# Second mixture of experts in couples of experts, with its weight places refilled in another order

## What was changed

Two experts are now taken together. Their 64 rows each stand side by side, one expert on each column half of the array, and each product runs over 512 columns. The sums over the two experts' rows are one product over 128 rows. Rows of a couple come in one transfer of 128 full rows, issued by ScalarE; before, GpSimd issued two of half rows for each expert. The blocks come in the order of the couples (gate, up, out; in each the first halves of both experts, then the second halves), and a half's places come free after that half's products (`half_used`). The blocks 19 to 22 refill the places of the first couple's gate, and only block 23 (`LATE`) takes the tokens' tile. The selection of the first couple's rows is made in one step of VectorE. The diff, cut to its core:

```diff
@@ -570,13 +571,18 @@
         stream.append("last")
 
 
-        steps_of = [("gate", 0), ("up", 0)]
-        for e in range(1, EXPERTS):
-            steps_of += [("gate", e), ("out", e - 1), ("up", e)]
-        steps_of.append(("out", EXPERTS - 1))
-        BLOCKS = [(kind, e, half) for kind, e in steps_of for half in range(2)]
+        BLOCKS = []
+        for e in range(0, EXPERTS, 2):
+            BLOCKS += [(kind, e + i, half) for kind in ("gate", "up", "out") for half in range(2) for i in range(2)]
         INDEX = {b: i for i, b in enumerate(BLOCKS)}
         EARLY = 6
+        LATE = PLACES - 1 + 4
+
+        def block_before(i):
+
+            if i < PLACES - 1 or i == LATE:
+                return None
+            return i - PLACES + (i < LATE)
 
         def pieces(a):
 
...
@@ -599,9 +605,10 @@
             first_slot.append(n)
             if e == "last":
                 extra_level = [0] * EXTRA
-                blocks = []
+                blocks, place = [], []
                 for i in range(len(BLOCKS)):
-                    q, r = i % PLACES, (n + i % PLACES - BEFORE) % RING
+                    place.append(min(i, PLACES - 1) if block_before(i) is None else place[block_before(i)])
+                    q, r = place[i], (n + place[i] - BEFORE) % RING
                     if q >= BEFORE:
                         q = q - RING if q >= BEFORE + RING else EXTRA
                     if q < EXTRA:
...
 
 
         TOKEN_BLOCKS = (2, 3, 0, 1)
-        BEHIND_UP = {4: (0, 1)}
-        BEHIND_GATE = {3: (2, 3)}
-        BEHIND_LAST = {4: (0, 1), 7: (2, 3)}
-        SUM_BANKS = {(EXPERTS - 1, 2): "proj", (EXPERTS - 1, 3): "proj"}
+        COUPLES = EXPERTS // 2
+        SUMS = [(0, 0), (1, 0), (0, 1), (1, 1)]
+        BEHIND_GATE = {3: (0, 1)}
+        BEHIND_UP = {1: (2, 3)}
+        SUM_BANKS = {(COUPLES - 1, 0): "proj", (COUPLES - 1, 1): "proj"}
...
+                    return w
+
+                halves_used = [0]
+
+                def used_up(kind, p, half, at):
+                    for i in range(2):
+                        slot_end["last", INDEX[kind, 2 * p + i, half]] = at
+
+                def half_done(kind, p, last):
+                    halves_used[0] += 1
+                    last.then_inc(half_used, 1)
+                    used_up(kind, p, 0, (half_used, halves_used[0]))
+
+                def rows_selected(q):
 
                     b = claim("turn")
                     for j in range(4):
-                        for h in range(2):
-                            c, at = (4 * h + j) * P, (2 * j + h) * cap
-                            last = chain(b[:, at:at + cap],
-                                         [(h_tok[:, t, c:c + P], pick_first[:, NB * e + t, 0:cap]) for t in range(NB)])
+                        c = (4 * q + j) * P
+                        last = chain(b[:, j * P:(j + 1) * P],
+                                     [(h_tok[:, t, c:c + P], pick_first[:, t, :]) for t in range(NB)])
                     last.then_inc(filled["turn"], 1)
-                    mark["rows", e] = use["turn"]
-
-                def rows_turned(e):
-                    pe.wait_ge(x_loaded, 16 * (EXPERTS - 1) + 32 * (e - 1))
+                    mark["rows", 0, q] = use["turn"]
...
+                def rows_turned(p, q):
+
+                    pe.wait_ge(couple_loaded, 16 * p)
                     b = claim("turn")
                     for j in range(4):
-                        last = pe.transpose(b[:, j * P:(j + 1) * P], x_rows[:, j * P:(j + 1) * P], ident)
+                        c = (4 * q + j) * P
+                        last = pe.transpose(b[:, j * P:(j + 1) * P], x_rows[:, c:c + P], ident)
                     last.then_inc(filled["turn"], 1)
-                    mark["rows", e] = use["turn"]
-
-                def hidden(kind, e, f, e_behind=None, behind={}):
+                    mark["rows", p, q] = use["turn"]
+
+                def hidden(kind, p, f, behind={}):
 
                     b = claim(f)
                     for k in range(KC):
                         if k % 4 == 0:
-                            w = expert_weights(kind, e, k // 4)
-                            if kind == "gate" and k == 0:
-                                got("turn", mark["rows", e])
-                        last = strips(b, HID[l], lambda p0, lo, ns: xg_t[:, k, cap * (e % 2):cap * (e % 2) + ns], w(k % 4),
-                                      k == 0, k == KC - 1)
+                            w = [expert_weights(kind, 2 * p + i, k // 4) for i in range(2)]
+                            if kind == "gate":
+                                got("turn", mark["rows", p, k // 4])
+                        at = k % 4 * FF
+                        for i in range(2):
+                            last = pe.matmul(b[cap * i:cap * i + cap, :], xg_t[:, k, cap * i:cap * i + cap],
+                                             w[i][:, at:at + FF], start=(k == 0), stop=(k == KC - 1))
+                        if k == 3:
+                            half_done(kind, p, last)
                         if k == KC - 1:
                             last.then_inc(filled[f], 1)
-                            mark[kind, e] = use[f]
+                            mark[kind, p] = use[f]
+                            used_up(kind, p, 1, (filled[f], use[f]))
                         if k in behind:
-                            combine(e_behind, behind[k])
-                    used_up(kind, e, f)
-
...
+                def output(p):
+
+                    got("score", mark["act", p])
                     b = [claim("outp") for _ in range(2)]
                     for half in range(2):
-                        w = expert_weights("out", e, half)
+                        w = [expert_weights("out", 2 * p + i, half) for i in range(2)]
                         for q in range(2):
-                            for k in (2 * half, 2 * half + 1):
-                                act_k = last_act_t[:, k % 2, 64 * (k // 2):64 * (k // 2) + 64]
-                                last = strips(b[q], OUT[l][q], lambda p0, lo, ns: act_k, w(k % 2), k == 0, k == 3)
+                            for k in range(2):
+                                at = k * D + 512 * q
+                                for i in range(2):
+                                    last = pe.matmul(b[q][cap * i:cap * i + cap, :],
+                                                     last_act_t[:, 2 * half + k, cap * i:cap * i + cap], w[i][:, at:at + 512],
+                                                     start=(half + k == 0), stop=(half + k == 2))
                             if half == 1:
                                 last.then_inc(filled["outp"], 1)
-                    mark["y", e] = use["outp"]
-                    used_up("out", e, "outp")
-
-                def combine(e, chunks):
-
-                    if 0 in chunks:
-                        got("turn", mark["pick", e])
-                        got("outp", mark["y", e])
+                        if half == 0:
+                            half_done("out", p, last)
+                    mark["y", p] = use["outp"]
+                    used_up("out", p, 1, (filled["outp"], use["outp"]))
+
+                def combine(p, chunks):
+
                     for c in chunks:
-                        t, at = c // 2, 64 * (c % 2)
-                        f = SUM_BANKS.get((e, c), "outp")
+                        t, q = SUMS[c]
+                        got("turn", mark["pick", p])
+                        got("outp", mark["y", p] - 1 + q)
+                        f = SUM_BANKS.get((p, c), "outp")
                         b = claim(f)
-                        pe.matmul(b[:, :], pick_t[at:at + 64, t * P:(t + 1) * P], last_y[at:at + 64, :],
-                                  start=True, stop=True).then_inc(filled[f], 1)
-                        mark["comb", e, c] = use[f]
-
-                pe.wait_ge(first_ready, l + 1)
+                        pe.matmul(b[:, :], pick_t[:, t * P:(t + 1) * P], last_y[q], start=True, stop=True
+                                  ).then_inc(filled[f], 1)
+                        mark["comb", p, c] = use[f]
+
+                pe.wait_ge(selection_ready, 1)
                 got("proj", h_tok_done)
                 got("turn", turn_done)
-                selected_rows(0)
-                hidden("gate", 0, "proj")
-                hidden("up", 0, "score")
-                pe.wait_ge(second_ready, 1)
-                selected_rows(1)
-                for e in range(1, EXPERTS):
-                    hidden("gate", e, "proj", e - 2, BEHIND_GATE if e > 1 else {})
-                    act_turned(e - 1)
-                    pick_turned(e - 1)
-                    if e + 1 < EXPERTS:
-                        rows_turned(e + 1)
-                    output(e - 1)
-                    hidden("up", e, "score", e - 1, BEHIND_UP if e + 1 < EXPERTS else BEHIND_LAST)
-                e = EXPERTS - 1
-                act_turned(e)
-                pick_turned(e)
```

(191 more changed lines are left out.)

34 lines of the change are left out of this document (4 added, 30 removed).

## The program it belongs to

```python
def moe(h, router_w, router_b, w1, w3, w2):
    ...
    comb = (jax.nn.one_hot(e_idx, N_EXPERTS, dtype=jnp.float32) * w[..., None]).sum(axis=1).astype(h.dtype)
    y = jnp.zeros_like(h)
    for e in range(N_EXPERTS):
        y = y + comb[:, e:e + 1] * ((jax.nn.silu(h @ w1[e]) * (h @ w3[e])) @ w2[e])
    return y
...
        x_lat = x_lat + g2 * y_lat.reshape(B, S, D)
```

## Where the time went without the edit

| what | value |
|---|---|
| time, median of 3 runs | 1494.72 us (1493.92 to 1495.83) |
| span of the profiled execution, on its only core | 1491.9 us |
| granted TensorE clock, mean | 0.999 of full speed |
| TensorE busy | 1433.5 us (96%) |
| VectorE busy | 540.6 us (36%) |
| ScalarE busy | 348.1 us (23%) |
| HBM traffic over the span | 366.94 MB, mean 246 GB/s |
| GpSimd busy | 135.6 us (9%) |

### Profiler output for the unedited kernel

How to read it: one execution, slowest core, us unless ns; L and a number is a source line. 1 busy time by engine, 2 the same in 40 slices (tenths; PEclk the granted TensorE clock), 3 DMA queues, 4 the chain that set the end, 5 groups by cost and what they waited for, 6 DMA issues and landing times.

```text
span 1491.9 us, 26959 instructions
## 1 busy us (share of the span) xinstructions
PE 1433.5 (96%) x11383; PEld 1019.9 (68%) x11383; DVE 540.6 (36%) x1342; ACT 348.1 (23%) x800; POOL 135.6 (9%) x198
## 2 busy tenths in 40 slices
PE   8999999999899999999999999999899999999988
PEld 5887778876646667465368999999575676555544
DVE  1725416154444276164241111111365513333333
ACT  3323222224321232272130010000242514011000
POOL 0310100101410000220020000000211001000000
PEclk9999999999999999999999999999999999999999
DMA  9573953739966301668247999999592065999997
GB/s 299 161 238 108 292 154 110 229 110 310 280 191 205 113 29 33 224 212 302 86 168 278 346 396 395 400 402 412 194 379 81 35 225 194 390 398 388 383 397 290
DMA packets 174844, 366.94 MB, mean 246 GB/s; under 512 B 20797, under 2 KB 139320, under 8 KB 150048
## 3 DMA queue, kind: packets, MB, share of 16 engines
q1 hardware_dynamic: 157568, 323.23, 60.7%
q0 software_dynamic: 11216, 32.49, 6.7%
q10 hardware_dynamic: 5968, 9.92, 1.8%
HBM read 345.20 MB, written 20.40 MB: 245 GB/s over the span
## 4 chain that ended last, share of the span: by engine, by line
PE 84%; DVE 6%; DMA 5%; ACT 4%; issue 1%; POOL 0%; DVEq 0%; ACTq 0%; SPq 0%
PE ps_proj L693 28%; PE ps_score L1385 9%; PE ps_outp L1385 9%; PE ps_proj L1385 9%; PE ps_outp L693 7%; PE ps_outp L1298 3%; DMA arena<-in_exp_w 2%; DMA ring<-in_exp_w 2%; PE ps_outp L1481 2%; PE ps_proj L812 1%; PE ps_score L862 1%; PE ps_turn L693 1%; PE ps_proj L1204 1%; PE ps_score L1298 1%; PE ps_score L1164 1%
## 5 line engine op out<-in xcount | busy, mean ns | idle before, releaser
L693 PE MATMUL ps_proj<-h_t,ring 128*128 128x256 f32 (+1 forms) x1168 | 313.1, 425 | 5.8 <-ACT h_t L2018 2.3
L693 PEld LDWEIGHTS ps_proj<-h_t,ring 128*128 128x128 f32 x1168 | 219.2, 190 | 92.3 <-issue 67.2
L1385 PE MATMUL ps_score<-ring,arena 128*32 128x384 f32 (+2 forms) x1600 | 101.5, 381 | 2.7 <-DMA ring<-in_exp_w 2.6
L693 PE MATMUL ps_proj<-ring,h_t 128*128 128x256 f32 x448 | 100.2, 381 | 0.5 <-ACT arena L2332 0.5
L1385 PEld LDWEIGHTS ps_score<-ring,arena 128*32 128x32 f32 (+1 forms) x1600 | 89.0, 112 | 14.6 <-issue 7.0
L1385 PE MATMUL ps_proj<-ring,arena 128*32 128x384 f32 (+2 forms) x1568 | 97.3, 380 | 1.4 <-DVE arena L3042 1.4
L1385 PEld LDWEIGHTS ps_proj<-ring,arena 128*32 128x32 f32 (+1 forms) x1568 | 89.7, 112 | 10.0 <-issue 3.0
L693 PEld LDWEIGHTS ps_proj<-ring,h_t 128*128 128x128 f32 x448 | 84.2, 190 | 15.0 <-issue 4.1
L1828 ACT ACTIVATE arena<-ps_proj 128x512 f32<-128x512 f32 (+3 forms) x62 | 34.9, 567 | 236.4 <-PE ps_proj L693 216.3
L1385 PE MATMUL ps_outp<-ring,arena 128*32 128x384 f32 (+2 forms) x1200 | 81.2, 423 | 1.3 <-DVE arena L3054 1.3
L1385 PEld LDWEIGHTS ps_outp<-ring,arena 128*32 128x32 f32 x1200 | 62.3, 110 | 14.9 <-DVE arena L3054 1.8
(11 more groups left out here) (429 smaller groups left out, 1991.5 us busy)
## 6 DMA issues: line engine op xcount, KB each, us to landing
ring<-in_exp_w SPq DMA_DIRECT2D x78, 1024.0 KB, 10.4
ring<-in_ada_w SPq DMA_DIRECT2D x48, 1024.0 KB, 6.3
ring<-in_output_blocks SPq DMA_DIRECT2D x42, 1024.0 KB, 10.6
ring<-in_w_in SPq DMA_DIRECT2D x30, 1024.0 KB, 6.8
arena<-in_exp_w SPq DMA_DIRECT2D x25, 1024.0 KB, 19.9
ring<-in_even_w_in SPq DMA_DIRECT2D x12, 1024.0 KB, 7.0
ring<-in_w_out SPq DMA_DIRECT2D x8, 1024.0 KB, 9.3
arena<-in_output_blocks SPq DMA_DIRECT2D x8, 1024.0 KB, 29.7
```

Source lines behind the costliest of these rows:

```text
L693: last = pe.matmul(out, w, a, start=(i == 0), stop=(i == len(pairs) - 1))
L1385: last = pe.matmul(b[p0:p0 + pn, c0:c0 + wn], x_of(p0, lo, pn), w(w0, wn), start=first and p0 not in strip[:i], stop=done and p0 not in st ...
```

## Measured

New time over old: 0.9905, so faster.

The changed kernel takes 1482.59 us (1482.15 to 1482.95), the kernel before 1495.28 us in the runs beside it: ratio 0.9905, 95% interval 0.9892 to 0.9918. The profiled span is 1480.8 us.

A forecast was written before the change was run, and what follows sets the result against it. The prediction took weight transfers to bound the kernel where the change acts: 1494.7 us less 5.0 for the filled idle stretch and 1.0 at the end gave 1488.7 us, 8 in 10 between 1485.5 and 1493.0.

The forecast's parts named there:

- Bytes stay the same: Whole kernel: the change moves as many bytes as before, so only the 5.0 and 1.0 us gains are subtracted from 1494.7.
- Regrouping is worth little by itself: TensorE's expert products: two experts side by side on 512 columns gain little, since both column halves were already in use.
- Four blocks then cover the hole. Gain: 5.0 us.: Sync queue before the long weight stretch: refills of four gate blocks ahead of the tokens' tile fill idle transfers, gaining 5.0 us.
- the hole: Stretch from 1256 to 1264 us, transfers' share 0.31 and 0.43, while the sync queue stood 17.1 us on the scattered rows.
- The wait for the first couple's rows: After the scatter, row load competing with weights: TensorE might wait some 10 us, giving 1499 us; slower had chance 0.09.
- the way to the other side: Strongest case for a slower kernel: late first rows, places freed late, longer last output stage, 1499 us; slower: 0.09.
- The tail: End of the kernel, last couple's output stage and sums: half the stage runs before the last weights land; 1 us shorter.

## Review

### Why the prediction was wrong

The direction was right, and so was the bound of the kernel before (its chain ends in weight transfers). The size was not: 6.0 us were forecast and 12.7 us measured, below the range. The kernel is faster because two limits gave way together: the weights come faster, since a couple's rows are now loaded into all 128 partitions in one transfer, and TensorE has less work. The prediction put both at nothing or little.

**"Bytes stay the same", and so the rate of the transfers.** This is the step that failed, and the main cause of the missing half. The sum read 392 GB/s at a busy share of 1.02 as what the transfers can do. It was a mean over stretches of about 420 GB/s and dips to about 330 GB/s, each some 4 us after an expert's rows were issued to 64 partitions. The change loads a couple's rows into all 128 partitions in one transfer; the dips are gone and the mean is 421 GB/s. Putting only the pieces back (64 partitions x 2 KB, same queue, same bytes) brought 391 GB/s and 1488.7 us, 6.1 us more than the changed kernel's 1482.6. In that run the pieces cost time in two ways side by side: the last weights came some 12 us later, and TensorE waited 9.6 us in place of 4.4 for the first couple's rows. Which of the two weighs more is not parted. Moving only the queue changed nothing: 1481.9 us with GpSimd's queue in the changed kernel, 1495.1 us with ScalarE's in the kernel before. Full rows of 4 KB on 64 partitions, in the kernel before, kept the dips, 392 GB/s and 1496.4 us. In the first mixture one transfer of 96 partitions x 4 KB made the same dip (332 and 303 GB/s).

The Trainium skill, "SBUF — State Buffer", section "Door 1: The DMA port swizzle", says that partitions 0 to 63 reach only 8 of the 16 ports through which transfers write the buffer. By that rule a load to 64 partitions would meet the weights on half of the ports. The traces do not show the ports, so this mechanism is not shown here. They show that while such loads landed, the engines' time per MB of weights rose from 38 to 48 us, and that a load of 96 partitions lowers the rate as well.

**"Regrouping is worth little by itself"**, as the same number of columns passes through the array. This step failed too. From a common point before the mixture to the end, TensorE was busy 250.7 us before and 238.6 us after. Selecting the first couple's rows takes 3.7 us in place of twice that, and a couple takes 27.26 us where two experts took 27.91 (1281.91 to 1309.82 us). This is what let the faster weights count: in the kernel before TensorE waited only 5.2 us for weights, so by an estimate from these waits a higher rate alone would have gained about 5 us. The regrouped kernel with 64-partition pieces and the tile first, that is without the faster transfers and without the refills, took 1490.5 us, 5.5 us less than the kernel before beside it (1496.0). By the traces, about 4 us of that come from selecting both first experts' rows at once: before, the tile was held 3.8 us beyond the scatter by the second selection, and its block is now issued 4.4 us earlier. That was read from the traces and not tried alone.

**"Four blocks then cover the hole. Gain: 5.0 us."** The share in the hole did rise from 0.31 and 0.43 to 1.01 and 0.97, but the refills did not earn the gain. With 64-partition pieces they were worth 1.8 us (1490.5 us without, 1488.7 with), not clear of the spread. With full rows on 128 partitions they cost 3.6 us: 1479.0 us with the tile first, 1482.6 as changed. That the kernel with only the pieces put back took 1488.7 us, the very figure forecast, is luck: its gain came mostly from the regrouping and not from the hole.

**The wait for the first couple's rows**, named as the way to the other side, came: 4.4 us in place of the 10 feared. The last scatter took 7.60 us and the row load 8.03 us beside the refills. It did not make the change a loss, but it cost more than its length: with the tile first, where TensorE does not wait for these rows, it is 6.0 us further on at the second couple's output product.

**The tail** was counted 1 us shorter. This term has no counterpart in the kernel after, as its end is no longer set by the last weights: none move after 1464 us, and the span ends at 1480.8 us. The end is TensorE's chain, 27.26 us for a couple, begun late by the wait for the rows. That is also why delaying the refills cost nothing.

### What to carry to other kernels

A busy share of 1.0 at some GB/s is not yet the ceiling of the transfers: look at the rate in short stretches, and at what else lands in the slow ones. Try to load small pieces beside a saturated stream into all 128 partitions in one transfer; the Trainium skill, "DMA: Bandwidth & Descriptors", section "Rules for kernel authors", advises one 128-partition transfer over two to the halves, and here one such transfer in place of four quarter pieces was worth 6.1 us of a 1,490 us kernel. Before counting what a faster stream gains, add up what the engine waits for it: beyond that the engine's own work must shrink. Before an idle stretch of a queue is filled, check what else uses the transfers just then: a small load on the critical path can lose more than the stream gains.

### What the runs showed of the hardware

- Row loads of 64 partitions lowered the whole rate from about 420 to 320 or 340 GB/s for some 4 us per expert, though they were only 4% of the bytes (0.26 MB of rows beside 6.3 MB of weights per expert), with a busy share still at 1.0. Queue (GpSimd's or ScalarE's) and piece (2 or 4 KB) made no difference to the mean of 391 or 392 GB/s. One transfer of 96 partitions (384 KB) lowered it to 332 and 303 GB/s for 4 us; one of 128 partitions (512 KB) left it at 421.
- After TensorE's wait of 4.4 us for the rows the granted clock averaged 0.70 from 1272 to 1280 us, between full speed and its lower level of one half. The first output stage of the couples then took 7.73 us; later ones at full clock took 7.09. Together with the shorter products before that stage, the wait cost some 6.0 us against the run without it, about 1.6 us more than its length (an estimate from the difference of the two traces).
- A product that selects rows took 275 ns over 64 columns and 274 ns over 128, so selecting for two experts at once halved that work (64 products, 7.5 us, to 32, 3.7 us).
